# A decoder layer on eight cores: head 0 projected block by block, early branch products, a gate chain in pieces, row scaling on ScalarE, and five output tiles

### What is the reference?

```python
def token_mixer(u, w_in, b_forget, w_branch_sb, w_branch_fox, w_out):
    proj = u @ w_in       # -> q,k,v of 8 stick-breaking heads, of 8 forgetting heads, f_logit, g_sb, g_fx
    ...
    log_f = log_sigmoid(f_logit + b_forget)
    cum = cumsum(log_f over time)                     # [8 heads, S]
    # stick-breaking: w = sigmoid(z_ts) * prod_{s<j<t}(1 - sigmoid(z_tj)), s < t;  o_sb = w @ v
    # forgetting:     p = softmax(q k / sqrt(128) + cum[t] - cum[s]), s <= t;      o_fx = p @ v
    merged = sigmoid(g_sb) * (o_sb @ w_branch_sb) + sigmoid(g_fx) * (o_fx @ w_branch_fox)
    return merged @ w_out

h = x + rms_norm(token_mixer(rms_norm(x, g0)), g1)    # D = 2048, S = 2048, f32 in and out
y = h + rms_norm((silu(u2 @ w_gate) * (u2 @ w_up)) @ w_down, g3)   # u2 = rms_norm(h, g2), D_FF = 5632
```

### Which lines change?

The three first weight tiles are loaded between the first blocks of x, and the projections of head 0 are done for one block of 128 tokens at a time, following each block's transpose with a lag of up to one block. The gate chain is cut from one item of the filler into three. In the forgetting heads the scaling of a row by its reciprocal sum moves from VectorE to ScalarE. The last head is filled with five gate tiles instead of three. Head outputs for `P5` get one tile for each head, 16 of them (four tiles of four heads before); those of the first nine heads are loaded during the last head. `P5` starts with the branch products of the first eight heads for two output blocks. `OUTP` has five rotating tiles (three before), stores through the queue of GpSimd (ScalarE before), and the transposes that it starts are spread differently. `merged` and `aT` are tracked in pieces. In the last stage loads go through GpSimd's queue, the residual first. The allocation code that finds room for the tiles is left out below.

```diff
         def g1_():
...
-            kb.op(DVE, "tensor_copy", dict(out=za.t[:, :], in_=bt[:, 0:128]), writes=[br_, za.r])
-            kb.op(PE, "matmul", dict(out=bt[:, 128:256], lhsT=pre_f, rhs=za.t[:, :], start=True, stop=True),
+            copy_out(i_, za.t[:, :], bt[:, 0:128], 1.0, [br_, za.r])
+        def g2_():
+            run_evq(bank=gt["i"])
...
+            kb.op(PE, "matmul", dict(out=bt[:, 0:128], lhsT=pre_f, rhs=za.t[:, :], start=True, stop=True),
                   reads=[za.r, cf.r], writes=[br_])
-            kb.op(DVE, "tensor_copy", dict(out=mx.t[:, 0:1], in_=bt[:, 255:256]), writes=[br_, mx.r])
+            copy_out(i_, mx.t[:, 0:1], bt[:, 127:128], 1.0, [br_, mx.r])
+        def g3_():
+            run_evq(bank=gt["i"])
             kb.op(DVE, "tensor_scalar", dict(out=cumL.t[:, :], in0=za.t[:, :], scalar1=mx.t[:, 0:1], scalar2=None,
...
+    def front_items(w3):
+        qT, kT, V = qkv[0]
+
+        def qk(i, b, w, dst, sc):
+            bt, br_ = banks[b]
+            kb.group(PE, [("matmul", dict(out=bt[:, i % 4 * 128:(i % 4 + 1) * 128], lhsT=w.t[:, k, :],
+                                          rhs=uTs(k, i * 128, (i + 1) * 128), start=(k == 0), stop=(k == KC - 1)))
+                          for k in range(KC)], reads=[w.r, uTr[i], uTg[i]], writes=[br_])
+            if i % 4 == 3:
+                copy_out(b, dst.t[:, (i - 3) * 128:(i + 1) * 128], bt[:, :], sc, [br_, dst.r])
...
+        return {"K": lambda i: qk(i, 0, w3[0], kT, 1.0), "Q": lambda i: qk(i, 5, w3[1], qT, SCALE), "V": v, "F": f_block}
...
     xload(0)
     kb.dma(SP, g1.ds, g1.t[:, :], grow[0], writes=[g1.r])
+    small_loads()
     for i in range(1, 4):
         xload(i)
-    small_loads()
-    for _ in range(3):
         ws.load()
...
+    FSEQ = {1: "K0 F0 K1 F1", 2: "Q0 Q1 K2 F2 Q2", 3: "V0 V1 V2 K3 F3 Q3"}
     todo = []
+    for i in range(4, NB):
+        todo += [f"{n_}{i}" for n_ in "KFQV"]
+    todo = ["V3"] + todo
     front_block(0)
     for i in range(NB):
         if i + 1 < NB:
             front_block(i + 1)
         front_turn(i)
...
+        if i == 14:
+            ws.ahead = 1
+            ws.pump()
+        if i < 4:
+            its = FSEQ.get(i, "").split()
+        else:
+            m_ = todo.index(f"V{i}") + 1 - min(i - 3, 4)
+            its = todo[:m_] if i < NB - 1 else list(todo)
+            del todo[:len(its)]
+        for it in list(its):
+            fi[it[0]](int(it[1:]))
...
-    kb.op(DVE, "memset", dict(ap=Pr.t[:, :], constant=1.0), writes=[Pr.r])
...
+        head_end = i == NB - 1
+        if late and head_end:
+            late.pop(0)()
...
-            kb.op(DVE, "tensor_scalar", dict(out=w_.t[:, 0:n], in0=w_.t[:, 0:n], scalar1=rc, scalar2=None, op0=ALU.mult),
+            kb.op(ACT, "activation", dict(out=w_.t[:, 0:n], in_=w_.t[:, 0:n], func=AF.Copy, scale=rc),
                   reads=[rcr[p]], writes=wh)
             turn(hx, i, row)
...
+        if h == NH - 1 and i == 7:
...
+            ot_early(range(4, 9))
+        if h == NH - 1 and i == 5:
...
+            ot_early(range(4))
...
-    gseq = [(0, 0), (0, 1), (1, 0)]
+    gseq = [(0, 0), (0, 1), (1, 0), (1, 1), (2, 0)]
...
+    def ot_load(h, hf):
+        kb.dma(POOL, OTt[h].ds, OTt[h].t[:, :], OTs[h, :, hf * 1024:(hf + 1) * 1024],
+               reads=[OT_res[h][2 * hf + i] for i in range(2)], writes=[OTt[h].r])
...
-            items = [lambda: None] * 4 + sum([gate_pre_items(gi) for gi in range(3)], [])
+            items = [lambda: None] * 4 + sum([gate_pre_items(gi) for gi in range(len(gseq))], [])
+            tail_items.extend(items[-4:])
+            items = items[:-4]
         if hx == 0:
-            items[8:8] = gits
+            items[16:16] = [gits[2]]
+            items[12:12] = [gits[1]]
+            items[8:8] = [gits[0]]
...
-    while pvq:
+    while len(pvq) > 1:
         pvq.pop(0)[1]()
+    for it in tail_items:
+        it()
+    pvq.pop(0)[1]()
...
-        for q in range(4):
-            kb.dma(POOL, OTh[q].ds, OTh[q].t[:, :, :], OTs[4 * q:4 * q + 4, :, t0:t0 + TH].rearrange("h p t -> p h t"),
...
+        for h in range(2 * NH):
+            if not (pre and h < 9):
...
+                ot_load(h, hf)
...
+        if pre:
+            gate(2, 1)
+            ws.ahead = 0
+            w01 = [ws.use(), ws.use()]
+            ws.load()
+            ws.load()
             for j in range(2):
-                if c < KC and not (pre and (c, j) in gseq):
+                for c in range(2):
+                    if (j, c) == (1, 1):
+                        ws.ahead = 1
+                        ws.pump()
+                    branch(c, w01[c], (j,))
+            ws.queue(SP)
+            ws.hold = False
+            ws.ahead = 4
+            ws.pump()
+        for c in range(3 if pre else 0, KC + 2):
+            for j in range(2):
+                if c < KC:
                     gate(c, j)
-            if c >= 2:
+            if c >= (4 if pre else 2):
                 branch(c - 2)
...
-            kb.dma(ACT, st.ds, dram[t_ * 128:(t_ + 1) * 128, n * 512:(n + 1) * 512], st.t[:, :],
+            kb.dma(POOL, st.ds, dram[t_ * 128:(t_ + 1) * 128, n * 512:(n + 1) * 512], st.t[:, :],
...
+    NST = 5
...
-    fill = Filler(hpass_items(0, 0), KC)
+    fill = Filler(hpass_items(0, 0), KC - 3)
...
     def mid1(n, g):
-        if n >= 1 and g in (0, 2) and n < 4:
-            k = (n - 1) * 2 + g // 2
-            for tb in ([k] if k < 4 else [4 + 2 * (k - 4), 5 + 2 * (k - 4)]):
-                load_u2T(0, tb, u2T, u2Tr)
+        if 4 * n + g in turns:
+            load_u2T(0, turns.index(4 * n + g), u2T, u2Tr)
+    turns = (1, 3, 5, 7, 9, 11, 12, 13)
...
     def lastload(tb):
...
-        kb.dma(SP, f_.ds, f_.t[:, 0:1536], ffs[rows, 0:1536], reads=ff_res[t_][0:3], writes=fq[tb % 3])
-        kb.dma(SP, h_.ds, h_.t[:, :], hs[rows, :], reads=[h_res[t_]], writes=[h_.r])
+        kb.dma(POOL, h_.ds, h_.t[:, :], hs[rows, :], reads=[h_res[t_]], writes=[h_.r])
+        kb.dma(POOL, f_.ds, f_.t[:, 0:1536], ffs[rows, 0:1536], reads=ff_res[t_][0:3], writes=fq[tb % 3])
```

More of the change, by code:

```diff
@@ L508, in copy_out, with at @@
             kb.op(DVE, "tensor_scalar", dict(out=dst, in0=src, scalar1=sc, scalar2=None, op0=ALU.mult), writes=wr)
+    def at(off, *a, **kw):
+        sv = al.top
+        al.top = off
+        sl = Slot(kb, *a, **kw)
+        assert sl.off == off
+        al.top = sv
+        return sl
     def gate_items():
@@ L524, in g0 @@
                   reads=[za.r], writes=[zf.r])
+        gt = {}
         def g1_():
-            bt, br_ = take_bank(cnt["p"] % 2)
+            i_ = cnt["p"] % 2
+            bt, br_ = take_bank(i_)
             cnt["p"] += 1
@@ L530, in g1_ @@
                   reads=[zf.r, cf.r], writes=[br_])
-            kb.op(DVE, "tensor_copy", dict(out=za.t[:, :], in_=bt[:, 0:128]), writes=[br_, za.r])
-            kb.op(PE, "matmul", dict(out=bt[:, 128:256], lhsT=pre_f, rhs=za.t[:, :], start=True, stop=True),
+            copy_out(i_, za.t[:, :], bt[:, 0:128], 1.0, [br_, za.r])
+            gt["i"] = i_
+        def g2_():
+            run_evq(bank=gt["i"])
+            i_ = cnt["p"] % 2
+            bt, br_ = take_bank(i_)
+            cnt["p"] += 1
+            kb.op(PE, "matmul", dict(out=bt[:, 0:128], lhsT=pre_f, rhs=za.t[:, :], start=True, stop=True),
                   reads=[za.r, cf.r], writes=[br_])
-            kb.op(DVE, "tensor_copy", dict(out=mx.t[:, 0:1], in_=bt[:, 255:256]), writes=[br_, mx.r])
+            copy_out(i_, mx.t[:, 0:1], bt[:, 127:128], 1.0, [br_, mx.r])
+            gt["i"] = i_
+        def g3_():
+            run_evq(bank=gt["i"])
             kb.op(DVE, "tensor_scalar", dict(out=cumL.t[:, :], in0=za.t[:, :], scalar1=mx.t[:, 0:1], scalar2=None,
@@ L537, in g1_ @@
             kb.dma(POOL, cumL.ds, Ls.rearrange("h b t -> (h b) t"), cumL.t[:, :], reads=[cumL.r], writes=[L_res])
-        return g0, [g1_]
+        return g0, [g1_, g2_, g3_]
     L_res = Res("Ls")
@@ L599, in proj_items, with v @@
         return kits, qits, vits
+    def front_items(w3):
[7 more added lines that the diff above has]
+                copy_out(b, dst.t[:, (i - 3) * 128:(i + 1) * 128], bt[:, :], sc, [br_, dst.r])
+        def v(i):
+            bt, br_ = banks[1]
+            kb.group(PE, [("matmul", dict(out=bt[:, i % 4 * 128:(i % 4 + 1) * 128], lhsT=uTs(k, i * 128, (i + 1) * 128),
+                                          rhs=w3[2].t[:, k, :], start=(k == 0), stop=(k == KC - 1)))
+                          for k in range(KC)], reads=[w3[2].r, uTr[i], uTg[i]], writes=[br_])
+            if i % 4 == 3:
+                copy_out(1, V.t[:, i - 3:i + 1, :].rearrange("p a b -> p (a b)"), bt[:, :], 1.0, [br_, V.r])
+        return {"K": lambda i: qk(i, 0, w3[0], kT, 1.0), "Q": lambda i: qk(i, 5, w3[1], qT, SCALE), "V": v, "F": f_block}
     ws = WStream(kb, wst + [wsx], SP)
@@ L621, in _emit @@
     xload(4)
-    kits = qits = vits = None
+    ws.ahead = 0
+    fi = front_items([ws.use() for _ in range(3)])
```

(172 more changed lines are left out.)

4 lines of the change are left out of this document (2 added, 2 removed).

### What does the profiler show before the change?

The page is one execution under the profiler, slowest core; times in us unless marked ns, Lnnn a source line. Parts: engine busy times, 40 slices in busy tenths (PEclk is TensorE's granted clock), DMA queues, the critical chain, the costliest instruction groups (busy, mean ns, idle before and its releaser), DMA issues.

```text
span 3876.8 us, 55898 instructions; the slowest of 8 cores (3855.6 to 3876.8 us)
## 1 busy us (share of the span) xinstructions
PE 3703.6 (96%) x20740; PEld 1818.3 (47%) x20740; DVE 1803.8 (47%) x1822; ACT 1002.8 (26%) x1657; POOL 263.9 (7%) x301
## 2 busy tenths in 40 slices
PE   5899999999879999999889999999999999999998
PEld 4456556566434444444334444444444444444443
DVE  5688989989943333344433333332222232232233
ACT  5477775444421101222111111110101000000001
POOL 0000000010001120122200000000000000000000
PEclk9999999999989999999999999999999999999999
DMA  7466656666663447576795654655665555555568
GB/s 244 111 143 136 141 128 144 151 158 149 139 214 139 157 169 254 200 247 230 250 228 183 236 190 185 233 190 190 200 207 190 185 217 185 185 197 204 174 217 260
DMA packets 429659, 732.98 MB, mean 189 GB/s; under 512 B 332736, under 2 KB 333120, under 8 KB 359888
## 3 DMA queue, kind: packets, MB, share of 16 engines
q1 hardware_dynamic: 383072, 529.04, 45.1%
q0 software_dynamic: 27888, 164.71, 12.3%
q10 hardware_dynamic: 18432, 35.66, 3.0%
HBM read 567.77 MB, written 81.85 MB: 168 GB/s over the span
## 4 chain that ended last, share of the span: by engine, by line
PE 78%; DVE 8%; DMA 7%; issue 4%; ACT 2%; SPq 1%; DVEq 0%; POOL 0%; ACTq 0%; POOLq 0%
PE ps L78 78%; DVE Pr L78 4%; DVE lg L78 2%; DMA mixs<-ost 1%; DMA out<-zf 1%; DVE W L78 1%; DMA OTh<-OTs 1%; SPq L78 1%; DMA WT<-W 1%; DMA xs<-x 1%; DVE wbf L78 1%; ACT W L78 0%; ACT kp L78 0%; DMA ffs<-ost 0%; DMA grow<-grow 0%
## 5 line engine op out<-in xcount | busy, mean ns | idle before, releaser
L78 PE MATMUL ps<-u2T,wbf 128*128 128x512 bf16 x5632 | 1218.7, 380 | 7.9 <-DMA u2T<-u2s 7.9
L78 PE MATMUL ps<-uT,wbf 128*128 128x512 bf16 x4096 | 939.5, 382 | 4.4 <-DVE wbf L78 4.4
L78 PEld LDWEIGHTS ps<-u2T,wbf 128*128 128x128 bf16 x5632 | 551.6, 98 | 674.7 <-issue 12.0
L78 DVE CAST wbf<-wst 128x2048 bf16<-128x2048 f32 x426 | 532.7, 1277 | 501.3 <-PE ps L78 423.8
L78 PEld LDWEIGHTS ps<-uT,wbf 128*128 128x128 bf16 x4096 | 397.1, 98 | 468.3 <-issue 18.1
L78 ACT ACTIVATE sg<-ps 128x512 f32<-128x512 f32 x304 | 179.6, 596 | 1416.0 <-PE ps L78 1405.9
L78 PE MATMUL ps<-wbf,aT 128*128 128x512 bf16 x2464 | 532.1, 379 | 2.2 <-DVE aT L78 2.2
L78 DVE TENSOR_TENSOR aT<-ps,sg 128x512 bf16<-128x512 f32 x176 | 121.6, 691 | 777.2 <-PE ps L78 776.0
L78 PEld LDWEIGHTS ps<-wbf,aT 128*128 128x128 bf16 x2464 | 241.0, 98 | 293.4 <-issue 3.2
L78 DVE TENSOR_TENSOR_SCAN Pr<-kp 128x2047 bf16<-128x2047 f32 (+15 forms) x128 | 310.0, 2422 | 37.3 <-ACT kp L78 27.2
L78 ACT ACTIVATE junk<-ps 128x512 bf16<-128x512 f32 x128 | 76.4, 597 | 811.5 <-DVE ost L78 766.3
(11 more groups left out here) (86 smaller groups left out, 1965.1 us busy)
## 6 DMA issues: line engine op xcount, KB each, us to landing
wst<-wfg_t SPq DMA_DIRECT2D x88, 1024.0 KB, 7.5
wst<-wfu_t SPq DMA_DIRECT2D x88, 1024.0 KB, 5.7
wst<-wfd_t SPq DMA_DIRECT2D x88, 1024.0 KB, 5.7
wst<-wg_t SPq DMA_DIRECT2D x60, 1024.0 KB, 6.6
wst<-wqkv_t POOLq DMA_DIRECT2D x43, 1024.0 KB, 5.9
wst<-wb_t SPq DMA_DIRECT2D x32, 1024.0 KB, 7.7
wst<-wo_t SPq DMA_DIRECT2D x32, 1024.0 KB, 7.6
xs<-x SPq DMA_DIRECT2D x16, 1024.0 KB, 12.1
```

Source lines behind the costliest of these rows:

```text
L78: ins = getattr(eng, meth)(**kw)
```

### How long did it take before?

| what | value |
|---|---|
| time, median of 3 runs | 3881.37 us |
| profiled execution, its own time | 3878.37 us |
| its span on the slowest core (3) | 3876.8 us |
| TensorE (PE) busy | 3703.6 us, 96% |
| VectorE (DVE) busy | 1803.8 us, 47% |
| ScalarE (ACT) busy | 1002.8 us, 26% |
| GpSimd (POOL) busy | 263.9 us, 7% |
| granted TensorE clock, slowest core | 0.988 of full speed |
| data moved | 732.98 MB, mean 189 GB/s |

### What was expected?

TensorE was taken to bound the kernel, busy 96% of the span; gains of 12 + 9 + 25 + 14 + 2 = 62 us gave a forecast of 3820 us, range 3792 to 3850.

### Faster or slower?

New time over old: 0.9729, so faster.

The changed kernel takes 0.9729 of the time before, 95% interval 0.9705 to 0.9753: 3776 us if the kernel before is put at 3881.4.

The account below looks back on a forecast made before the run.

Parts of the forecast that it names:

- four places: Front, first head, last head with hand-over, second output projection with surroundings: where 173 us idle or lower-clock stretches could be won.
- the scaling in the last head: Last head: VectorE, 70.90 of 86.00 us busy, holds it; row scaling leaves VectorE, part of the 25 us there.
- The front: 46 to 115.5 us: projecting each block as it lands leaves less work behind the last transpose and starts earlier; 12 us.
- The first head: 11.9 us idle, clock 0.87: cutting the gate chain lets projections run while VectorE reaches its copies; 9 us.
- The last head and the hand-over: 37.8 us idle, clocks 0.88 and 0.83: 20 us from idle time plus 5 for the clock.
- the fill: Last head: two more gate tiles fill TensorE; part of the 25 us, no size of its own.
- the split products: Hand-over: they cover the wait for head outputs; part of the 25 us, no size of their own.
- The output projections: Second one and surroundings, 29.1 us idle at 0.95: five tiles instead of three and earlier transposes return 14 us.
- a DMA share of 0.87: Second output projection and surroundings: said to limit the 14 us gain there.
- earlier transposes: Second output projection and surroundings: with five tiles instead of three, they return 14 us.
- The end: End of the kernel: gives perhaps 2 us.
- The way to a slower kernel: Scaling of 0.76 us becomes about 2.00 on ScalarE; 128 rows delayed 0.6 us add 79 us, about 3898; slower: 0.06.

### Why was the prediction wrong?

The forecast had the direction and a part of the mechanisms, and its sum was too small: 62 us where the stages sum to about 100 and the timed runs to 105.

**The main cause of the outcome.** TensorE makes the same products with fewer stalls: its idle time in the profiled execution fell from 173.2 to 100.5 us and its busy time, at a granted clock of 0.993 instead of 0.988, by another 20.6 us. The largest share, 30.5 us, lies between the start of the last head and the first output projection. There the order of the weight stream counts most: when the weights were let go ahead of the first branch products again (with all head outputs loaded late), the 256 KB tiles took 22.4 us to land instead of 7.3, TensorE waited 21.2 us instead of 6.8, and the stretch grew by 17.6 us. With three gate tiles in the last head instead of five it grew by 8.9 us. That these two add up was not shown; if they do, 4 us are not taken apart. Next come the stages around the two output projections with 28.9 us together, the front with 16.5 and the seven forgetting heads before the last with 14.7. About 57 of the 100 us were taken away again by undoing a part (17.6, 8.9, 14.5, 10.4, 5.1 and 0.6); for the others the cause is read from waits or stays open.

**The step that failed first: the premise that only idle time and stretches at a lower granted clock could be won, in four places.** It put the seven steady forgetting heads at nothing, without a reason; the moved row scaling was credited to the last head alone. These seven run at a granted clock of 1.00, with TensorE busy for 97% of the time. But each took 59.67 us of which TensorE was busy 58.45, and busy itself held groups drawn out by waits: the same 482 matmuls fit into 57.52 us, which is what a head takes now. With the scaling put back on VectorE in the changed kernel the head took 59.67 us again, and the seven heads 14.5 us more; moved alone in the old kernel it saved 12.9 us. VectorE, which empties the score tiles that TensorE needs, was busy 53.71 of 59.67 us. With 90% it was not full, and TensorE still waited for it: TensorE's waits on it were 11.3 us over these heads on core 3, and 2.9 us after.
The Trainium skill, "Perfetto Trace Analysis", section "Optimizing Scalar/DVE Operations", says that an operation with a fast mode on VectorE may still be worth moving to ScalarE if VectorE is saturated. The trace agrees, and goes further: the scaling became 2.6 times as long (0.76 to 1.99 us) and VectorE was only 90% busy, and the move paid.

**The same step the other way: the scaling in the last head.** It was counted as a help there. With the scaling put back on VectorE the last head and hand-over took 365.7 us, against 368.9 with it on ScalarE, so it costs 3.2 us there; moved alone in the old kernel it saved 1.4 us of this stretch. On core 3 the move shortens TensorE's waits on VectorE (from 8.0 to 3.4 us) and lengthens those for the transposing DMA of the row weights (from 3.5 to 11.1 us). With late loads, and the scaling still on ScalarE, there were none; so the 11.1 us came only with both together, early loads and the scaling on ScalarE.

**The front: right in kind, sized at 12, measured 16.5 us.** TensorE's busy time before 46 us nearly doubled (10.60 to 20.37 us on core 3). Undoing the projection by blocks and its order of loads cost 10.4 us; the rest of the gain remained without it, and what carries it (the earlier cast of the next weights, the moved fill of ones, an exponential run ahead on ScalarE) was not taken apart.

**The first head: 9 forecast, 5.9 measured.** On core 3 the wait of 9.4 us on the gate chain's copy on VectorE is gone, and one of 2.3 us on its second copy, now on ScalarE, has come. No run undid the cut of the chain alone; the gain stayed when the projection by blocks was undone (65.5 us, against 64.7 in the changed kernel and 70.6 before).

**The last head and the hand-over: 25 forecast, 30.5 measured.** The size was near partly by luck, for the reasons were partly wrong. Named were the fill (8.9 us, right), the scaling (a cost of 3.2 us) and the split products that cover the wait (they were in place when TensorE waited 21.2 us, so by themselves they don't). Not named was that the weights had shared the DMA engines with the head outputs: in the kernel before a 1 MB tile of head outputs took 28.5 us to land beside ten weight tiles. Loading nine of sixteen tiles early changed the stretch by 0.7 us, nothing measurable: it takes away the wait for them, but beside these loads the transposes of the row weights took 5.8 us to land instead of 2.5.
The Trainium skill, "DMA: Bandwidth & Descriptors", section "Queues, rings and completion order", says that each DMA engine goes round the queues that have work, packet by packet. The runs fit this, without showing the packets: the head outputs, on a queue of their own, were not ahead of the weights on another, and were quick when the weights were held back.

**The output projections: 14 forecast, 28.9 measured** (7.5 + 10.7 + 10.7). This is the term that was mis-sized most. It was set at the second projection; the first had no term of its own. The limit that the forecast named, a DMA share of 0.87, did not hold: on core 3 the second projection now runs at a share of 1.00 and takes 117.26 us instead of 129.33. Five tiles are worth 5.1 us in the second projection and 0.6 in the first, as the kernel with three tiles showed; what else shortened them (stores off ScalarE's queue, the merged tile in pieces, where a traced wait of 3.4 us in the first is gone) was not separated. The last 10.7 us lie in the first gate and up products of the feed-forward part, where the traced wait of 7.9 us for a transposed block is gone; the forecast had named earlier transposes, and no run undid them.

**The end: 2 forecast, 5.4 measured**, not tested.

**The way to a slower kernel** that was named, rows delayed by the longer scaling on ScalarE, did not come in the steady heads: ScalarE is busy 45.59 of 57.52 us in one, and TensorE has no idle time there.

### What carries over to other kernels?

When the engine that bounds a kernel is at 97%, compare one period of the loop with the same matmuls unstalled: groups drawn out by waits count as busy, and 2 us in each of seven heads are 15 us. An engine that empties accumulators can be worth relieving before it is full, even if the work grows longer on the other engine. At a hand-over look at what else moves on the DMA engines when the awaited tiles are loaded, and try holding prefetches back there; loading earlier may bring nothing, if other transfers that are awaited run at that time.

### What did the runs show that was not expected?

An operation 2.6 times as long on the engine that it moved to (0.76 to 1.99 us) shortened the period of the loop by 2.15 us. And 256 KB loads that landed in 7.3 us took 22.4 us when a stream of 1 MB weights ran on another queue: a queue of their own gave them no priority here. Loaded early, they in turn held up the transposes of the row weights (5.8 us to land instead of 2.5).
